# Forgetting attention in a hybrid trunk: a head's scores and decay as one float32 matmul of 66 rows, instead of a float32 matmul of 64 rows and a float32r matmul of 4 rows

## The edit

Keys and queries get a tile of 8 heads each (`kh`, `qh`), every head on partitions 0 to 63; partitions 64 and 65 hold F and ones for the queries, and ones and -F for the keys. ScalarE evicts the even heads and VectorE the odd ones. F and -F, unrounded and unsplit, go from 8 partitions to a row in DRAM and from there to one partition of `qh` and of `kh`; GpSimd writes the ones in each layer. A head's scores are then one float32 matmul of 66 rows for each block of queries.

```diff
-        qT = sb("qT", [P, 4, S], c=mix)
-        kT = sb("kT", [P, 4, S], c=mix)
+        qh = sb("qh", [P, HA, S], c=mix)
...
+        kh = sb("kh", [P, HA, S], c=mix)
...
-            pool.memset(f_query[:, :, :].bitcast(F32), 1.0).then_inc(s_fone, 1)
-            pool.memset(f_key[:, :, :].bitcast(F32), 1.0).then_inc(s_fone, 1)
-            pool.wait_ge(s_fone, 2)
-
             for l in range(L):
                 if l > 0:
                     inverse_root(2 * l)
+                    pool.wait_ge(zero_rows, 16 * (NE + 1))
+                    pool.wait_ge(n_rstd, TT * (2 * l + 1))
+                pool.memset(qh[DH:DH + 2, :, :], 1.0).then_inc(s_fone, 1)
+                pool.wait_ge(s_fone, 2 * l + 1)
+                pool.memset(kh[DH:DH + 2, :, :], 1.0).then_inc(s_fone, 1)
+                if l > 0:
                     pool.wait_ge(g_lin, l)
                 pool.dma_start(wa2[:, :], w_a2[l]).then_inc(wa2_loaded, 16)
-                pool.wait_ge(s_rows, 3 * (l + 1))
-                for j in range(2):
-                    for i in range(2):
-                        pool.dma_start(f_query[i:97 + i:32, j, :], f_parts[4 * j:4 * j + 4, i, :]).then_inc(s_frow[j], 16)
-                        pool.dma_start(f_key[2 + i:99 + i:32, j, :], f_parts[4 * j:4 * j + 4, 2 + i, :]).then_inc(s_frow[j], 16)
+                pool.wait_ge(s_fone, 2 * (l + 1))
+                pool.wait_ge(s_rows, 2 * (l + 1))
+                pool.dma_start(f_rows[0:1, :].rearrange("a (h t) -> (a h) t", t=S), f_sum).then_inc(s_fout, 16)
+                pool.dma_start(f_rows[1:2, :].rearrange("a (h t) -> (a h) t", t=S), f_neg).then_inc(s_fout, 16)
+                pool.wait_ge(s_fout, 32 * (l + 1))
+                pool.dma_start(qh[DH:DH + 1, :, :].rearrange("p h t -> p (h t)"), f_rows[0:1, :]).then_inc(s_frow, 16)
+                pool.dma_start(kh[DH + 1:DH + 2, :, :].rearrange("p h t -> p (h t)"), f_rows[1:2, :]).then_inc(s_frow, 16)
...
-                act.copy(kT[:, :, :].rearrange("p a t -> p (a t)"), banks(0 if G0 % 2 == 0 else 2, 2)).then_inc(evac_act, 1)
+                act.copy(kh[0:DH, 0::2, :], banks(0 if G0 % 2 == 0 else 2, 2)[0:DH, :].rearrange(
+                    "p (a t) -> p a t", t=S)).then_inc(evac_act, 1)
...
-                act.mul(qT[:, :, :].rearrange("p a t -> p (a t)"), banks(2 if G0 % 2 == 0 else 0, 2), DH ** -0.5).then_inc(evac_act, 1)
+                act.mul(qh[0:DH, 0::2, :], banks(2 if G0 % 2 == 0 else 0, 2)[0:DH, :].rearrange(
+                    "p (a t) -> p a t", t=S), DH ** -0.5).then_inc(evac_act, 1)
...
                 split_to(units_until(G0 + 1))
+                dve.wait_ge(m_used, units_until(G0))
+                if l == 1:
+                    dve.wait_ge(zero_rows, 16 * (NE + 1))
+                dve.tensor_copy(kh[0:DH, 1::2, :], banks(0 if G0 % 2 == 0 else 2, 2)[DH:P, :].rearrange(
+                    "p (a t) -> p a t", t=S)).then_inc(s_odd, 1)
...
-                dve.tensor_copy(f_parts[:, 0, :], f_sum).then_inc(s_rows, 1)
-                dve.wait_ge(s_rows, 3 * l + 1)
-                dve.tensor_tensor(f_parts[:, 1, :], f_sum, f32(f_parts[:, 0, :]), ALU.subtract).then_inc(s_rows, 1)
-                dve.wait_ge(s_rows, 3 * l + 2)
-                dve.tensor_scalar(f_parts[:, 2:4, :], f32(f_parts[:, 0:2, :]), -1.0, None, ALU.mult).then_inc(s_rows, 1)
+                dve.sem_inc(s_rows, 1)
+                dve.tensor_scalar(f_neg, f_sum, -1.0, None, ALU.mult).then_inc(s_rows, 1)
...
                 split_to(units_until(G0 + 2) + 1)
+                dve.wait_ge(m_used, units_until(G0 + 1))
+                dve.tensor_scalar(qh[0:DH, 1::2, :], banks(2 if G0 % 2 == 0 else 0, 2)[DH:P, :].rearrange(
+                    "p (a t) -> p a t", t=S), DH ** -0.5, None, ALU.mult).then_inc(s_odd, 1)
                 dve.wait_ge(g_ln, l + 1)
                 link(dve.tensor_tensor(lg[0], lg[1], lg[2], ALU.subtract))
...
                         pe.wait_ge(evac_act if who == "act" else evac_dve, evacuated(g - 2, who))
+                        if p < 4:
+                            pe.wait_ge(s_odd, 2 * l + p - 1)
...
                     if h == 0:
-                        pe.wait_ge(s_frow[0], 64 * (l + 1))
+                        pe.wait_ge(s_frow, 32 * (l + 1))
                         pe.wait_ge(evac_act, evacuated(G0 + 1, "act"))
+                        pe.wait_ge(s_odd, 2 * (l + 1))
                         pe.wait_ge(g_neg, l + 1)
-                    if h == 4:
-                        pe.wait_ge(s_frow[1], 64 * (l + 1))
...
-                        pe.matmul(ps[:, bank, cols], qT[r:r + DH, m, q], kT[r:r + DH, m, 0:nk], start=True, stop=False)
-                        ins = pe.matmul(ps[:, bank, cols], f_query[g:g + 4, h // 4, q], f_key[g:g + 4, h // 4, 0:nk],
-                                        start=False, stop=True)
+                        ins = pe.matmul(ps[:, bank, cols], qh[0:DH + 2, h, q], kh[0:DH + 2, h, 0:nk], start=True, stop=True)
```

More of the change, by code:

```diff
@@ L147, in hybrid_trunk @@
         probs = sb("probs", [P, 2, 3 * P], c=mix)
-        f_query = sb("f_query", [100, 2, S], F32R, c=mix)
-        f_key = sb("f_key", [100, 2, S], F32R, c=mix)
         f_sum = merged[0:HA, 4, :]
-        f_parts = sb("f_parts", [HA, 4, S], F32R, c=mix)
+        f_neg = merged[0:HA, 5, :]
         logf = merged[0:HA, 2, :]
@@ L188, in hybrid_trunk @@
         assert at[0] <= 3 * UN
-        attC = qT[:, :, :].rearrange("p a t -> p (a t)")
-        states = kT[:, 0:3, :].rearrange("p a t -> p (a t)").rearrange("p (n m e) -> p n m e", n=3, m=NPAIR)
+        attC = qh[:, 0:4, :].rearrange("p a t -> p (a t)")
+        states = kh[:, 0:3, :].rearrange("p a t -> p (a t)").rearrange("p (n m e) -> p n m e", n=3, m=NPAIR)
         oC = vA[:, :, :].rearrange("p a t -> p (a t)")
@@ L250, in hybrid_trunk @@
         y_rows = nc.dram_tensor("y_rows", [YROW + 1, D], F32).ap()
+        f_rows = nc.dram_tensor("f_rows", [2, HA * S], F32).ap()
         ps = ctx.enter_context(nc.psum_tensor("ps", [P, 8, 512], F32))
@@ L275, in hybrid_trunk @@
         s_aTc, s_ln, s_rows, s_fone = sem("s_aTc"), sem("s_ln"), sem("s_rows"), sem("s_fone")
-        s_frow = [sem(f"s_frow{j}") for j in range(2)]
+        s_fout, s_frow, s_odd = sem("s_fout"), sem("s_frow"), sem("s_odd")
         gain0_loaded = sem("gain0_loaded")
@@ L1647, in head_scores @@
                     if h == 0:
-                        pe.wait_ge(s_frow[0], 64 * (l + 1))
+                        pe.wait_ge(s_frow, 32 * (l + 1))
                         pe.wait_ge(evac_act, evacuated(G0 + 1, "act"))
+                        pe.wait_ge(s_odd, 2 * (l + 1))
                         pe.wait_ge(g_neg, l + 1)
-                    if h == 4:
-                        pe.wait_ge(s_frow[1], 64 * (l + 1))
                     if h >= 2:
                         pe.wait_ge(a_max, a - 1)
-                    r, m, g = (h % 2) * DH, h // 2, 32 * (h % 4)
                     bank = BX + h % 2
```

## The computation

```python
def fox_attention(q, k, v, f_logit, b_f):
    log_f = jax.nn.log_sigmoid(f_logit.astype(jnp.float32) + b_f.astype(jnp.float32))
    F = jnp.cumsum(log_f, axis=1).transpose(0, 2, 1)
    ...
    def one_block(args):
        qb, Fqb, blk = args
        s = jnp.einsum('bhqd,bhkd->bhqk', qb, kh).astype(jnp.float32) * scale
        s = s + (Fqb[..., :, None] - F[..., None, :])
        q_pos = blk * Q_BLOCK + jnp.arange(Q_BLOCK)
        s = jnp.where(k_pos[None, :] <= q_pos[:, None], s, -jnp.inf)
        p = jax.nn.softmax(s, axis=-1)
        return jnp.einsum('bhqk,bhkd->bhqd', p.astype(vh.dtype), vh)
    ...
def hybrid_mixer(h, ...):
    proj = h @ w_in
    ...
    merged = g_a * (o_a @ w_pa) + g_b * (o_b @ w_pb) + g_c * (o_c @ w_pc)
    return merged @ w_o
```

## Where the time went without the edit

| what | value |
|---|---|
| time, median of 3 runs | 1529.47 us (1529.3 to 1529.66) |
| the profiled execution, its own time | 1530.3 us |
| span of the profiled execution | 1528.8 us |
| granted clock of TensorE | 0.998 |
| busy: TensorE matmuls, weight loads | 1497.4 us (98%), 1297.1 us (85%) |
| busy: VectorE, ScalarE, GpSimd | 72%, 60%, 4% |
| chain of waits: TensorE, VectorE, ScalarE | 94%, 3%, 1% |
| score matmuls (L1660, 64 rows) | x64, 271/375/480 ns (min/median/max) |
| decay matmuls (L1661, 4 rows) | x32, 321/350/384 ns |

### Its profile

The page is one execution under the profiler, slowest core; times in us unless marked ns, Lnnn a source line. Parts: engine busy times, 40 slices in busy tenths (PEclk is TensorE's granted clock), DMA queues, the critical chain, the costliest instruction groups (busy, mean ns, idle before and its releaser), DMA issues.

```text
span 1528.8 us, 22404 instructions
## 1 busy us (share of the span) xinstructions
PE 1497.4 (98%) x8722; PEld 1297.1 (85%) x8722; DVE 1104.8 (72%) x984; ACT 918.8 (60%) x860; POOL 67.8 (4%) x101
## 2 busy tenths in 40 slices
PE   7999999999999999999999999999999999999996
PEld 6889999899998889999788888888888888888884
DVE  5646466544446646465698989888898888888887
ACT  5554434434434643534477777777777777777774
POOL 3000000100000100000020000000000000000200
PEclk9999999999999999999999999999999999999999
DMA  7543443765526444432798998989989899998992
GB/s 324 178 154 141 160 150 117 295 244 190 186 88 248 167 141 144 156 140 81 316 342 355 382 423 335 411 347 393 423 325 417 343 396 393 352 419 343 384 421 86
DMA packets 60734, 417.02 MB, mean 273 GB/s; under 512 B 7249, under 2 KB 7345, under 8 KB 12417
## 3 DMA queue, kind: packets, MB, share of 16 engines
q1 hardware_dynamic: 54864, 397.43, 66.4%
q0 software_dynamic: 5808, 18.73, 3.2%
HBM read 405.06 MB, written 11.01 MB: 272 GB/s over the span
## 4 chain that ended last, share of the span: by engine, by line
PE 94%; DVE 3%; ACT 1%; issue 1%; DMA 1%; POOL 0%; POOLq 0%; DVEq 0%; ACTq 0%
PE ps L1554 30%; PE ps L1556 29%; PE ps L1555 29%; PE ps L1891 1%; PE ps L1660 1%; PE ps L1685 1%; PE ps L1661 1%; DMA merged<-in_gain 1%; PE ps L1671 0%; DVE w_lo L1027 0%; PE ps L1898 0%; DMA raw<-in_moe_gu 0%; DVE w_lo L1319 0%; POOL rstd L509 0%; ACT w_hi L832 0%
## 5 line engine op out<-in xcount | busy, mean ns | idle before, releaser
L1319 DVE TENSOR_TENSOR w_lo<-raw,w_hi 128x2048 fp32r<-128x2048 f32 x261 | 597.9, 2291 | 79.8 <-ACT w_hi L832 73.4
L832 ACT CAST w_hi<-raw 128x2048 fp32r<-128x2048 f32 x260 | 497.9, 1915 | 169.0 <-PE ps L1556 166.6
L1554 PE MATMUL ps<-act_hi,w_hi 128*128 128x256 f32 x1120 | 319.1, 285 | 1.6 <-DVE act_lo L1018 1.6
L1555 PE MATMUL ps<-act_lo,w_hi 128*128 128x256 f32 x1120 | 317.1, 283 | 0.0
L1556 PE MATMUL ps<-act_hi,w_lo 128*128 128x256 f32 x1120 | 317.0, 283 | 0.0
L1027 DVE TENSOR_TENSOR w_lo<-raw,w_hi 128x2048 fp32r<-128x2048 f32 x80 | 182.7, 2290 | 144.4 <-ACT w_hi L640 144.4
L1554 PE MATMUL ps<-w_hi,xs_hi 128*128 128x512 f32 x708 | 284.2, 401 | 0.6 <-DVE w_lo L1319 0.6
L1556 PE MATMUL ps<-w_hi,xs_lo 128*128 128x512 f32 x708 | 276.8, 391 | 0.0
L1555 PE MATMUL ps<-w_lo,xs_hi 128*128 128x512 f32 x708 | 276.0, 390 | 0.0
L640 ACT CAST w_hi<-raw 128x2048 fp32r<-128x2048 f32 x80 | 152.3, 1908 | 164.5 <-PE ps L1556 161.6
L1554 PEld LDWEIGHTS ps<-act_hi,w_hi 128*128 128x128 f32 x1120 | 214.9, 192 | 5.1 <-issue 3.7
(11 more groups left out here) (320 smaller groups left out, 1697.5 us busy)
## 6 DMA issues: line engine op xcount, KB each, us to landing
raw<-in_moe_gu SPq DMA_DIRECT2D x174, 1024.0 KB, 9.5
raw<-in_moe_w SPq DMA_DIRECT2D x88, 1024.0 KB, 9.6
raw<-in_mix_w SPq DMA_DIRECT2D x80, 1024.0 KB, 4.9
raw<-in_dense_gu SPq DMA_DIRECT2D x22, 1024.0 KB, 4.9
raw<-in_dense_w SPq DMA_DIRECT2D x11, 1024.0 KB, 4.8
x_rows<-zeros POOLq DMA_DIRECT2D x8, 512.0 KB, 6.6
xtok<-x_rows POOLq DMA_DIRECT2D x7, 512.0 KB, 8.2
y_rows<-yrow POOLq DMA_DIRECT2D x7, 512.0 KB, 9.0
```

What stands on the lines that cost most here:

```text
L832: act.copy(w_hi[:, slot, :], src).then_inc(e_hi[t], 1)
L1319: dve.tensor_tensor(w_lo[:, slot, :], raw[:, 3 * t + fs, :] if src is None else src, f32(w_hi[:, slot, :]), ALU.subtract).then_inc(e_lo[t], 1)
L1554: pe.matmul(o, a_hi, b_hi, start=start, stop=False, skip_group_check=True)
L1555: pe.matmul(o, a_hi, b_lo, start=False, stop=False, skip_group_check=True)
```

## Measured

Run time went down by 1.2%.

| | before | after |
|---|---|---|
| time, median | 1529.57 us (1529.3 to 1530.11, 4 runs) | 1511.71 us (1511.56 to 1512.0, 4 runs) |
| span of the profiled execution | 1528.8 us | 1510.3 us |
| TensorE matmuls busy | 1497.4 us (98%) | 1479.1 us (98%) |

The ratio is 0.9882, with a 95% interval of 0.987 to 0.9894: 17.9 us less, over twice the 8.1 us that were forecast.

The account below looks back on a forecast made before the run. The prediction took TensorE to bound the mixer: 1529.5 - 8.8 (decay matmuls) + 0.4 (waits, 0.2 us a layer) + 0.3 (GpSimd's ones) = 1521.4 us, between 1518.5 and 1526.5; faster by over 0.2% had 0.86.

Parts of the forecast that it names:

- TensorE bounds the mixer: Mixer: TensorE is busy 98%, with 94% of the chain of waits; what it no longer issues between panels comes off the end.
- The term of 8.8 us for the decay matmuls: Head scores between two panels: removing the decay matmuls saves 0.25 + 0.30 us a head, 8.8 us over 16 heads.
- the float32 pairs: Score matmuls of a head: 0.42 and 0.63 us to next start, the same with 66 rows as with 64.
- The rival named in the prediction: Score matmuls: 66 float32 rows take half as long again, 0.53 us a head; about 1530 us (within 0.2% 0.09, slower 0.05).
- the queries' copy on VectorE: Ahead of the subtraction: moves decay chain and queries' eviction about 0.6 us, using up 0.66 us slack; 0.2 us a layer allowed.
- the 1.00 us assumed: VectorE moving odd heads out of PSUM: about as long as ScalarE's eviction of the same width, 1.00 us.
- The keys' copy: VectorE's move of the keys' odd heads out of PSUM: falls into idle time of VectorE.
- the cumulative decay's way through DRAM: Two transfers in a row, 1.7 to 5.0 us each, starting near 36 us, needed at 54: no wait.
- The 0.3 us allowed for GpSimd's writing of ones: Start of layer 1: GpSimd's writes run beside VectorE's normalisation; 0.3 us allowed.

## Review

### Why the time fell by twice what was forecast

The main cause of the 17.9 us is that a head's scores no longer take TensorE from 128 weight rows to 64 or 4 and back. A head's scores stand in TensorE's line between two panels, a panel being the matmuls of one projection. Before, a head went from a panel's 128 rows to 64, 4, 64, 4 and back to 128: five changes, about 0.17 us each on average, beside the decay matmuls' own time. After, the 66 rows stand beside 128 without a pause, and none of the five is left. The 16 heads gained 17.1 us in the traces.

The mean price of a change comes out the same four ways. With 64 rows instead of 66 in the changed kernel (two changes a head) the stretch from panel to panel grew from 1.02 to 1.36 us: 0.34 / 2 = 0.17. With an added float32r matmul of 4 rows instead of one of 128 behind each score matmul (four changes) it was 1.94 us against 1.26: 0.68 / 4 = 0.17. And the kernel before against the one after (five changes) is 2.11 - 1.02 = 1.09 us, of which two matmuls without a change, as the added 128-row ones show, are 1.26 - 1.02 = 0.24: 0.85 / 5 = 0.17. With the decay matmuls alone left out of the kernel before (three changes and two matmuls fewer) it fell from 2.11 to 1.37 us: (0.74 - 0.24) / 3 = 0.17. It is a mean: with the added 4-row matmuls the block of 128 columns grew from 0.29 to 0.57 us and that of 256 columns from 0.60 to 0.94, and the transposes behind them by 0.06. In the traces a weight load normally starts 0.12 us ahead of its matmul, while the one before it runs; at such a change it starts only together with its own matmul, after a pause. What TensorE does in that pause no trace shows.

The Trainium skill, page TensorEngine Tiling (Array Packing), Key Properties, says that "Changing tiling mode (not just tile) drains the TensorE", and its section Available Configurations has 64 and 32 rows as modes beside the untiled one of 128. The traces agree as far as they go: changes to 64 rows or 4 rows and back cost 0.17 us each on average, and 66 rows beside 128 cost nothing. The changed kernel may still have changes of another kind: behind the same panel, the matmuls of a head's values, whose weights are 128 rows by 64 columns, start 0.21 us after the last matmul and not 0.12 in both kernels (173.94 to 174.15, and 164.57 to 164.78). That the 64 columns are the reason is not shown; no run isolates it.

Point by point:

- That TensorE bounds the mixer and that what leaves its line leaves the end was right: 14 heads at about 1.09 us and the two first heads' 0.88 and 0.90 us give 17.1 us, against 17.9 us in the medians.
- The term of 8.8 us for the decay matmuls, 0.25 + 0.30 us a head, was too low. With them alone left out of the kernel before, the time fell by 12.15 us. The term counted from a decay matmul's start to the next start, and left out that the pairs ahead of them were stretched too: 1.04 us with them, 0.85 us without.
- The step that failed outright is that the float32 pairs "should cost the same with 66 rows as with 64, since their columns stay". With the same columns, a head's two float32 matmuls (four records in the trace) took 1.04 us to the next start before, 0.85 us without the 4-row neighbours, and 0.65 us with 66 rows. Going from 66 rows to 64 in the changed kernel cost 5.4 us. The rival named in the prediction, that matmuls of 66 rows would take half as long again because they no longer fit one half of the array, had the sign wrong: they became shorter.
- That the queries' copy on VectorE would push the evictions onto the path by about 0.2 us a layer was right: the first head started 0.48 us after the panel's last matmul, about 0.25 us later than an unhindered one, and gained about 0.2 us less than the rest. VectorE's copy itself took 1.23 us and not the 1.00 us assumed, and the queries' eviction, measured from the panels, moved by 0.7 us and not 0.6. The keys' copy did fall into VectorE's idle time: TensorE is 0.82 us ahead of the kernel before both in front of it (15.87 for 16.69) and behind it (40.76 for 41.58).
- That the cumulative decay's way through DRAM would cause no wait was right: the last transfer was issued at 38.05 us and transfers into the two tiles landed within 2.1 to 4.9 us of issue, against a use at 53.3.
- The 0.3 us allowed for GpSimd's writing of ones beside VectorE's normalisation were not there: from the first inverse root to the first panel of layer 1 it is 6.37 us in both traces (473.84 to 480.21, 464.47 to 470.84).
- About 0.8 us at the start was in no term. In the profiled execution of the kernel before, the first matmuls of layer 0's first panel start 0.21 us apart for 1.6 us; after, 0.12 us apart from the second on. The granted clock is 1.00 in these stretches of both. The trace of the kernel before without its decay matmuls shows the slow start too, and the other three variants' don't. Its cause stays open; no run was made for it, and it may belong to the execution and not to the kernel: both executions whose traces show it took longer than their kernel's median (1530.3 us against 1529.57, and 1518.81 against 1517.75). So it is not part of the explanation of the 17.9 us. The two profiled executions are 18.5 us apart, of which about 17.1 us lie in the heads, 0.8 us in this start, and 0.7 us behind the last instruction on VectorE, where the output is written and the kernels are alike; what the medians hold of the last two no run shows.

### What to carry to other kernels

Before counting a small matmul by its own slot, look at the row counts of its neighbours: here a change from 128 or 66 weight rows to 64 or 4, or back, cost TensorE about 0.17 us on average, on the way in and again on the way out. Merging operands so that one matmul has 66 rows, instead of two with 64 and 4, was worth 17.9 us, where leaving the 4-row matmuls out was worth 12.15 us. Only 4, 64, 66 and 128 rows were compared, and no other count. If few-row matmuls must stay, putting those of one row count next to each other should keep the pauses few, as the sixteen records of 64 rows at 0.10 us each suggest. In a profile the sign is a weight load that starts together with its matmul, after a pause of the loads, and untouched neighbours that are longer beside it than elsewhere. A short lead alone is not the sign: at a panel's start behind the transposes, with 128 rows on both sides, the load leads by only 0.02 us (66.42 for 66.44 in the changed kernel) and follows the load before it without a gap.

### What the runs showed of the hardware that was not expected

- A change of weight rows between neighbouring matmuls: about 0.17 us on average, for 128 to 64 and back and for 66 to 4 and back; 128 to 66: none.
- Float32 meeting float32r costs little next to that: two added float32r matmuls of 128 rows between float32 ones made a head 0.24 us longer in all.
- VectorE moves 64 x 1024 float32 from the upper 64 partitions of PSUM to the lower 64 of SBUF in 1.23 us, where ScalarE takes 1.00 us for its 64 x 1024 from the lower ones.
